# First expert's tokens found by counting and taken by one-hot products, in place of a sort and an indirect gather

## The chip, the cores and the metric

The kernel runs on one core of one Trainium2 chip, in float32. What counts is the device time of one execution in microseconds (us). Times within the trace are us from the start of the span of one profiled execution.

## The reference

Two layers over 512 latent tokens of width 1024 (with 256 context tokens that only the first layer's attention reads). Layer 0 mixes by attention, layer 1 by a gated short convolution; each then has an expert-choice mixture of 16 experts, which is where the change sits:

```python
def ec_moe(h, w_router, w_gate, w_up, w_down):
    b, n, d = h.shape
    cap = EC_CAPACITY * n // N_EXPERTS               # 2 * 512 // 16 = 64
    logits = jnp.einsum('bnd,de->ben', h, w_router, preferred_element_type=jnp.float32)
    aff = jax.nn.softmax(logits, axis=1)             # over the experts
    g, idx = lax.top_k(aff, cap)                     # each expert takes its 64 best tokens
    xs = jax.vmap(lambda hb, ib: hb[ib])(h, idx)
    a = jnp.einsum('becd,edf->becf', xs, w_gate)
    u = jnp.einsum('becd,edf->becf', xs, w_up)
    y = jnp.einsum('becf,efd->becd', jax.nn.silu(a) * u, w_down) * g[..., None].astype(h.dtype)
    return jax.vmap(lambda yb, ib: jnp.zeros((n, d), yb.dtype).at[ib.reshape(-1)].add(yb.reshape(-1, d)))(y, idx)
```

`h` is the token row, normalised and modulated by a scale and a shift; the result is multiplied by a gate row and added to the residual stream.

## The kernel before, in words

Each engine has one program in order; semaphores tie them together. `P` is 128, tokens stand in four tiles of 128 (`XT`), `acc` holds the residual stream (tokens on the partitions).

**Mixer end and router** (`mixer_out` on TensorE; `router_part` on VectorE and ScalarE). TensorE writes the mixer's output product tile by tile (L1010) and between the products turns finished rows (L1023), forms router logits (L1034, L1043) and turns the softmaxed weights `aff` so that experts stand on 16 partitions (`gates_T`, L1065). VectorE adds the product to the stream (`add_mix`, L1988 and L1991), copies turned rows (L1999), computes the softmax (`gates`, `weigh`, last instruction L2015) and copies the turned weights into `affT` (L2019). Then it picks the 64 best tokens of every expert by rounds of 8 (`best`: L2028, L2029, L2031), 8 rounds for tokens 0 to 255, and 8 for tokens 256 to 511. The first eight lie beside products; the second eight follow the last softmax. Both lists are merged (L2089 to L2092), the row numbers are turned to one slot per partition (L1130), and VectorE writes `row_no` (L2094), `row_f` and `gate_e`. ScalarE meanwhile stores the normalised rows to DRAM (`xn_rows`, L1511).

**Experts** (`experts`). GpSimd fetches the rows of an expert by an indirect DMA (L2331) into `xs`. TensorE turns them (`rows_T`, L1143), VectorE modulates them into `xsT` (`modulate_first` with L2116 for expert 0, `modulate` for the others) and `halves` multiplies with the weights (L1163): for each expert gate, up, down, each in two halves of 2 MB. I call such a half a chunk; chunk n = 0 to 95 in the order of use, chunks 0 to 5 being expert 0. Between the chunks TensorE turns the hidden rows (L1208) and spreads the result of the expert before back over the tokens by one-hot products (L1173), which VectorE adds (L2142). TensorE's `keep_clock` (L1059) is a product that nothing reads.

**Weights.** SyncE loads the chunks in order into a ring of 11 places; the place of chunk n is reloaded once TensorE has used it (`used`, `half_used`). One chunk of expert 0, `ASIDE` = 3, has no place in the ring: its four quarters lie in rooms that are free only then (`gate_mix`, `ada_part`, `pick` with `tok_ids`, and `y_s` with `affT`), loaded by `load_aside` (L523, L525). `RING` is the list of all other chunks, so the twelfth load onwards waits for the use of chunks 0, 1, 2, 4, 5, 6 and so on. Three of the first reloads come in pieces (L501, L503). SyncE issues in order: the last eighth of the chunk aside waits for the lists and for expert 0's gather before the reloads start. In layer 0 the bias row of the next mixer is loaded into `gate_mix` (L420) once the chunk aside has been used, and VectorE's `take_gate_rows` (L1645) waits for it.

**Around it.** In layer 0 TensorE also collects two modulation sums between the softmax and the first expert (`ada_collect`, L668 and L671), which VectorE's `ada_take` needs; in layer 1 `gate_sum` (L658) makes the gate row.

## Time and profile before

| | us |
|---|---|
| median of 3 runs (1556.73, 1559.84, 1559.65) | 1559.65 |
| span of the profiled execution | 1558.9 |
| TensorE matmul busy | 1481.5 (95%) |
| VectorE busy | 668.7 (43%) |
| ScalarE busy | 230.9 (15%) |
| GpSimd busy | 80.9 (5%) |
| bytes moved | 504.96 MB, mean 324 GB/s |

For the profiled execution only the span, from the first to the last instruction, is shown; what lies around it is in the runs alone, and the median is 0.75 us above the span. A busy share is an average over stages that are limited by different things, so the stages have to be looked at one by one. A product of float32 leaves two records in the trace.

### The profile page before, as it was taken

The numbers are of one execution on the slowest core, as the hardware profiler recorded it, in microseconds if no ns is written. First come the engines' busy times: TensorE is split into PE (matmuls) and PEld (weight loads), VectorE is DVE, ScalarE is ACT, GpSimd is POOL, SyncE is SP. The second block draws the span as 40 slices with busy tenths as digits, with TensorE's granted clock in tenths as the row PEclk, the third lists the DMA queues.
The fourth block names the chain that finished last, engine by engine and source line by source line (L and its number), as shares of the span: only waits on it lengthen the run. The fifth ranks groups of instructions, "written<-read, shape, count | busy, mean of one in ns | idle before, by whom it ended". The sixth has DMA issues, their size and how long they took to land.

```text
span 1558.9 us, 16161 instructions
## 1 busy us (share of the span) xinstructions
PE 1481.5 (95%) x6748; PEld 687.0 (44%) x6748; DVE 668.7 (43%) x1147; ACT 230.9 (15%) x416; POOL 80.9 (5%) x72
## 2 busy tenths in 40 slices
PE   7999999999899999999889999999899999998897
PEld 4555655554333333333222688854333333332232
DVE  2568777433723232322222778734423223232223
ACT  2134344333300000000000300014100000000000
POOL 0010010000000000000000033000000000000000
PEclk9999999999999999999999999999999999999999
DMA  9953221497699999999999913472899999999996
GB/s 322 380 179 126 87 76 54 178 381 331 237 364 425 428 425 428 426 428 427 425 429 427 387 72 111 162 276 113 307 414 427 427 426 427 426 427 427 427 427 292
DMA packets 70321, 504.96 MB, mean 324 GB/s; under 512 B 8319, under 2 KB 18782, under 8 KB 42346
## 3 DMA queue, kind: packets, MB, share of 16 engines
q1 hardware_dynamic: 66346, 490.83, 77.1%
q0 software_dynamic: 2752, 8.92, 1.6%
q10 hardware_dynamic: 1152, 4.19, 0.7%
q8 instruction: 54, 0.88, 0.2%
q14 instruction: 17, 0.14, 0.0%
HBM read 497.62 MB, written 6.29 MB: 323 GB/s over the span
## 4 chain that ended last, share of the span: by engine, by line
PE 72%; DMA 20%; DVE 6%; issue 1%; ACT 1%; SPq 1%; DVEq 0%; ACTq 0%; POOLq 0%
PE ps L1163 30%; DMA work<-in_exp_w_up_dram 12%; PE ps L1256 9%; PE ps L1010 7%; DMA ring<-in_exp_w_up_dram 6%; PE ps L1173 5%; PE ps L917 3%; PE ps L876 2%; PE ps L821 2%; PE ps L708 2%; PE ps L817 2%; PE ps L880 1%; PE ps L903 1%; PE ps L1208 1%; DMA ring<-in_ada_w_dram 1%; PE ps L1143 1%
## 5 line engine op out<-in xcount | busy, mean ns | idle before, releaser
L1163 PE MATMUL ps<-ring,small 128*64 128x512 f32 x1648 | 368.3, 595 | 16.0 <-DMA ring<-in_exp_w_gate_dram 11.2
L1163 PE MATMUL ps<-work,small 128*64 128x512 f32 x1392 | 312.0, 595 | 15.6 <-DMA work<-in_exp_w_gate_dram 12.0
L2142 DVE TENSOR_TENSOR work<-ps,work 128x1024 f32<-128x1024 f32 x120 | 141.3, 1219 | 309.4 <-PE ps L1173 309.4
L1163 PEld LDWEIGHTS ps<-ring,small 128*64 128x64 f32 x1648 | 115.0, 137 | 260.4 <-issue 227.3
L1163 PEld LDWEIGHTS ps<-work,small 128*64 128x64 f32 x1392 | 96.7, 137 | 222.6 <-issue 189.2
L1173 PE MATMUL ps<-small 64*128 64x512 f32 x480 | 127.4, 628 | 0.0
L2152 DVE TENSOR_TENSOR small<-small,ps 128x512 f32<-128x512 f32 x32 | 22.0, 687 | 175.3 <-issue 150.1
L1540 ACT ACTIVATE small<-ps 128x512 f32<-128x512 f32 x32 | 19.1, 598 | 505.8 <-PE ps L1163 505.8
L2331 POOL DMA_INDIRECT small<-xn_rows,row_no x32 | 31.1, 972 | 985.9 <-PE ps L1143 683.2
L2161 DVE SCALAR_TENSOR_TENSOR small<-ps,gate_e,gate_ffn 128x512 f32<-128x512 f32 x32 | 24.0, 750 | 129.0 <-PE ps L1163 129.0
L1544 ACT ACTIVATE small<-ps 128x512 f32<-128x512 f32 x32 | 19.1, 598 | 345.2 <-PE ps L1208 345.2
L1256 PE MATMUL ps<-ring 128*128 128x256 f32 x288 | 65.3, 380 | 0.6 <-DVE ring L2183 0.6
L1256 PE MATMUL ps<-ring,work 128*128 128x256 f32 x288 | 65.2, 379 | 0.0
L1010 PE MATMUL ps<-ring 128*128 128x512 f32 x128 | 59.4, 602 | 0.8 <-ACT ring L1428 0.8
L1010 PE MATMUL ps<-ring,work 128*128 128x512 f32 x128 | 59.4, 602 | 0.6 <-DVE work L2259 0.6
L1173 PEld LDWEIGHTS ps<-small 64*128 64x128 f32 x480 | 38.7, 185 | 47.1 <-issue 40.1
L1256 PEld LDWEIGHTS ps<-ring 128*128 128x128 f32 x288 | 54.4, 190 | 8.6 <-issue 1.2
L1256 PEld LDWEIGHTS ps<-ring,work 128*128 128x128 f32 x288 | 54.6, 190 | 7.8 <-DVE work L2232 0.5
L817 PE MATMUL ps<-work 128*128 128x512 f32 x96 | 45.3, 616 | 4.0 <-DVE work L1773 3.2
L876 PE MATMUL ps<-work 128*128 128x384 f32 x128 | 44.3, 489 | 0.6 <-issue 0.6
L1888 DVE TENSOR_REDUCE stat<-ps 128x1 f32<-128x768 f32 x32 | 30.5, 953 | 26.1 <-PE ps L880 26.1
L708 PE MATMUL ps<-ring 128*128 128x512 f32 x80 | 37.9, 607 | 0.0
(322 smaller groups left out, 1418.2 us busy)
## 6 DMA issues: line engine op xcount, KB each, us to landing
ring<-in_exp_w_down_dram SPq DMA_DIRECT2D x37, 2048.0 KB, 36.3
ring<-in_exp_w_up_dram SPq DMA_DIRECT2D x32, 2048.0 KB, 28.7
ring<-in_exp_w_gate_dram SPq DMA_DIRECT2D x31, 2048.0 KB, 36.6
work<-in_exp_w_gate_dram SPq DMA_DIRECT2D x29, 2048.0 KB, 32.3
work<-in_exp_w_up_dram SPq DMA_DIRECT2D x28, 2048.0 KB, 38.2
work<-in_exp_w_down_dram SPq DMA_DIRECT2D x27, 2048.0 KB, 31.4
ring<-in_ada_w_dram SPq DMA_DIRECT2D x34, 1024.0 KB, 8.2
ring<-in_ada_w_dram SPq DMA_DIRECT2D x4, 2048.0 KB, 8.0
```

Source lines behind the costliest of these rows:

```text
L708: last = mm(PS[:, c, :], w_in[:, m, c * P:(c + 1) * P], hT[:, m, CX:KEYS], start=m == 0, stop=m == KC - 1)
L817: last = mm(PS[:, b, :], kvlT[:, q, (s - XT) * P:(s - XT + 1) * P], w_kvb[:, q, n * BANK:(n + 1) * BANK], start=q == 0, stop=q == KVC - 1)
L821: last = mm(PS[:, b, 0:2 * QK], qlT[:, q, s * P:(s + 1) * P], w_qb[:, q, n * 2 * QK:(n + 1) * 2 * QK], start=q == 0, stop=q == QC - 1)
L876: mm(PS[:, 2 * j + h, 0:SCR], qT[:, j, t * P:(t + 1) * P], kT[:, j, h * SCR:(h + 1) * SCR], start=True, stop=False)
L917: last = mm(PS[:, 6, j * 2 * P:(j + 1) * 2 * P], kv[:, q, 256 * j + NOPE:256 * j + NOPE + VD], pT[j][:, q, m * 2 * P:(m + 1) * 2 * P], sta ...
L1010: last = mm(PS[:, 2 * (t % 2) + h, :], mixT[L][:, k, t * P:(t + 1) * P], w_out[L][h][:, k, :], start=k == 0, stop=k == KC - 1)
L1163: last = mm(PS[64 * h:64 * h + 64, bank, :], lhsT[:, m * P + 64 * j:m * P + 64 * j + 64], aside[m][h] if n == ASIDE else slot_rows[sl][:, ...
L1173: last = mm(PS[:, 4 + 2 * (t % 2) + h, :], pick[64 * h:64 * h + 64, t * P:(t + 1) * P], y_s[64 * h:64 * h + 64, :], start=True, stop=True)
L1256: ins = mm(PS[:, bank_of(u, q), 0:T // 2], left[:, k, :], right[:, k, :], start=k == 0, stop=k == KC // 2 - 1)
L1888: own.link(v.tensor_reduce(stat[:, 66 + j:67 + j], PS[:, 2 * j:2 * j + 2, 0:SCR], AX.XY, ALU.max))
L2142: v.tensor_tensor(row, PS[:, b:b + 2, :], row, ALU.add).then_inc(added[L], 1)
L2331: g.indirect_dma_start(out=xs, out_offset=None, in_=xn_half, in_offset=bass.IndirectOffsetOnAxis(ap=row_no[:, e:e + 1], axis=0)).then_inc( ...
```

## The change

Expert 0's slots are no longer read off the sorted lists. For each token the changed kernel counts how many tokens have a greater weight for expert 0, plus the earlier ones with an equal weight (`count`, `count_own`, `first_rows`): `gates_T` also turns expert 0's column, broadcast to 128 partitions, so that every partition sees all the weights of a tile (`row_at`), and VectorE compares and sums them in one instruction. The count is the token's rank, that is its slot. One-hot matrices of rank against slot then give the 64 rows (`first_gather`, scaled by the root so that they are normalised) and the slot's gate and token number (`first_slots`) by products; ScalarE copies the rows to `xs`. The second eight rounds of `best` are split: one round ahead of `modulate_first`, seven behind it. The turning of the lists is moved between chunks 2 and 3 (`slots_turned`). The chunk aside becomes chunk 4, its last quarter is loaded whole by ScalarE's queue behind `slots_turned`, `rows_T(1)` is moved between chunks 4 and 5, `take_gate_rows` ahead of `modulate(1)`. `keep_clock` has 2 products per layer in place of 10 and 12, and GpSimd gathers from expert 1 on. Some small tensors share room.

```diff
-        aff = view(sb("aff", XT * E), 0, XT, E)
+        aff = view(sb("aff", XT * (E + 1)), 0, XT, E + 1)
+        earlier, slot_iota = sb("earlier", P), smal
+        above, rank = view(stat, 72, XT, 5), stat[:, 20:20 + XT]
...
-        ASIDE = 3
+        ASIDE = 4
...
+            sp.dma_start(earlier, tok_in[0:1, 0:P].to_broadcast([P, P])).then_inc(count_in, 16)
...
             def load_aside_rest(L):
 
                 sp.wait_ge(xn_st0[L], 16 * XT // 2)
                 sp.wait_ge(xn_st1[L], 16 * XT // 2)
-                load_aside(L, 2, None)
-                sp.wait_ge(slots_f, 2 * L + 1)
-                sp.wait_ge(xs_in0[L], 16)
-                load_aside(L, 3, 1)
+                load_aside(L, 2)
...
-            sp.wait_ge(part_ps[0], XT)
-            load_aside(0, 3, 0)
...
                 def gates_T(t):
                     pe.wait_ge(lg_aff, XT * L + t + 1)
-                    if t >= 1:
-                        pe.wait_ge(affT_sb[L], t)
-                    tr(PS[0:E, 7, 0:P], aff[:, t, :], ident).then_inc(affT_ps, 1)
+                    tr(row_at(t), aff[:, t, 0:1].to_broadcast([P, P]), ident).then_inc(affT_ps, 1)
+                    tr(gates_at(t), aff[:, t, 0:E], ident).then_inc(affT_ps, 1)
+
+                def first_gather():
+                    pe.wait_ge(slots_f, 4 * L + 1)
+                    for t in range(XT):
+                        for h in range(2):
+                            last = mm(PS[64 * h:64 * h + 64, 2, :], one_hot_r[:, t, :], acc[:, t, h * HALF:(h + 1) * HALF],
+                                      start=t == 0, stop=t == XT - 1)
+                    last.then_inc(slots_T, 1)
+
+                def first_slots():
+                    pe.wait_ge(slots_f, 4 * L + 2)
+                    for h in range(2):
+                        for t in range(XT):
+                            last = mm(PS[64 * h:64 * h + 64, 7, 0:E + 1], one_hot[:, t, :], aff[:, t, :], start=t == 0, stop=t == XT - 1)
+                    last.then_inc(slots_T, 1)
...
+                gates_T(2)
                 rows(3, 1)
                 logits(3, 1)
                 fold_logits(3)
-                gates_T(2)
                 gates_T(3)
+                keep_clock(2)
+                first_gather()
+                first_slots()
...
-                pe.wait_ge(sq, XT * (L + 1))
-                keep_clock((7, 8)[L])
-                for n in range(2):
-                    pe.wait_ge(slots_f, 2 * L + n + 1)
-                    tr(PS[:, (7, 0)[n], 0:E], lists[3 + n], ident[0:E, 0:E]).then_inc(slots_T, 1)
-
-                keep_clock((3, 4)[L])
...
+                def slots_turned():
+
+                    pe.wait_ge(silu_ok, E * L + 1)
+                    for n in range(2):
+                        pe.wait_ge(slots_f, 4 * L + n + 3)
+                        for h in range(2):
+                            last = mm(PS[64 * h:64 * h + 64, (7, 0)[n], 0:E], (slots_i, slots_v)[n], ident[0:E, 0:E], start=True, stop=True)
+                        last.then_inc(slots_T, 1)
...
-                    halves(1, xsT, 6 * e + 2)
-                    if e < E - 1:
+                    halves(1, xsT, 6 * e + 2, slots_turned if e == 0 else None)
+                    if 1 <= e < E - 1:
                         rows_T(e + 1)
...
-                    halves(2, hidT, 6 * e + 4)
+                    halves(2, hidT, 6 * e + 4, (lambda: rows_T(1)) if e == 0 else None)
...
             def experts(L):
+                act.wait_ge(slots_T, 4 * L + 1)
+                f(xs, PS[:, 2, :], ACT.Copy).then_inc(xs_first, 1)
                 for e in range(E):
                     act.wait_ge(used[L], 6 * e + 2)
                     if e >= 1:
                         act.wait_ge(hid_T[L], e)
                     f(hid, PS[:, 0, :], ACT.Silu).then_inc(silu_ok, 1)
+                    if e == 0:
+                        act.wait_ge(slots_T, 4 * L + 4)
+                        for room, h in ((y_s, 0), (aff_room, 1)):
+                            act.dma_start(room, aside_rows(L)[:, 3, h * BANK:(h + 1) * BANK]).then_inc(aside_in, 16)
...
+                def count(t, n, row, op, to):
+                    v.tensor_scalar(to[:, 0:row.shape[1]], row, aff[:, t, 0:1], None, op, ALU.add, accum_out=above[:, t, n:n + 1])
+
+                def count_own(t, row, to):
+                    count(t, 3, row, ALU.is_gt, to)
+                    return v.scalar_tensor_tensor(out=to[:, P:2 * P], in0=row, scalar=aff[:, t, 0:1], in1=earlier, op0=ALU.is_equal, op1=ALU.mult,
+                                                  accum_out=above[:, t, 4:5])
+
+                def first_rows():
+                    own.link(v.tensor_reduce(rank, above, AX.X, ALU.add))
+                    for t in range(XT):
+                        last = v.tensor_scalar(one_hot_r[:, t, :], slot_iota, rank[:, t:t + 1], stat[:, 8 + t:9 + t], ALU.is_equal, ALU.mult)
+                    last.then_inc(slots_f, 1)
+                    v.tensor_tensor(one_hot, rank.unsqueeze(2).to_broadcast([P, XT, CAP]),
+                                    slot_iota.unsqueeze(1).to_broadcast([P, XT, CAP]), ALU.is_equal).then_inc(slots_f, 1)
+                    take_gates(XT - 1)
+                    dve.wait_ge(slots_T, 4 * L + 2)
+                    v.tensor_tensor(row_f[:, 0:1], PS[:, 7, E:E + 1], half_no, ALU.add)
+                    v.tensor_copy(gate_e[:, 0:1], PS[:, 7, 0:1])
...
                 take_parts(3)
+                count(2, 0, aff_rows, ALU.is_ge, tested)
                 root(3)
                 gates(3)
+                count_own(2, row_at(2), tested)
                 take_gates(2)
                 weigh(3)
-                take_gates(3)
-                best(1, 0, CAP // 8)
...
+                count(3, 0, aff_rows, ALU.is_ge, xT)
+                count(3, 1, row_at(2), ALU.is_ge, xT[:, 2 * P:3 * P])
+                dve.wait_ge(affT_ps, 2 * XT * (L + 1) - 1)
+                for t in range(3):
+                    count(t, 2, row_at(3), ALU.is_gt, xT[:, (3 + t) * P:(4 + t) * P])
+                own.link(count_own(3, row_at(3), xT[:, 6 * P:8 * P]))
+                first_rows()
+                best(0, 7, 8)
+                best(1, 0, 1)
...
+                modulate_first(L)
+                best(1, 1, CAP // 8)
...
+                    if e == 0 and L == 0:
+                        take_gate_rows(PAIRS)
                     if e < E - 1:
                         modulate(e + 1)
...
-                for e in range(E):
+                for e in range(1, E):
                     gather(e)
```

Order of TensorE from the last softmax to expert 0, layer 0 (a product `64x512` is half the array's columns). Before:

```order
L1065 MATMUL ps<-ident,aff 16x128 x2
L668 MATMUL ps<-ident,ada_part 128x128 x8
L671 MATMUL ps<-ada_part,ident 128x512 x2
L1059 MATMUL ps<-work,ident 128x512 x7
L1130 MATMUL ps<-ident,small 128x16 x2
L1059 MATMUL ps<-work,ident 128x512 x3
L1143 MATMUL ps<-ident,small 128x128 x4
L1163 MATMUL ps<-work,small 64x512 x24
L1163 MATMUL ps<-gate_mix,small 64x512 x2
```

The same place in the changed kernel (L1069 and L1070 are `gates_T`, L1076 `first_gather`, L1084 `first_slots`, L1174 `slots_turned`, L1195 the chunks, L1240 the turn of the hidden rows, L1164 `rows_T`):

```order
L1069 MATMUL ps<-ident,aff 128x128
L1070 MATMUL ps<-ident,aff 16x128
L1065 MATMUL ps<-work,ident 128x512 x2
L1076 MATMUL ps<-work,small 64x512 x8
L1084 MATMUL ps<-aff,small 64x17 x8
L674 MATMUL ps<-ident,ada_part 128x128 x8
L677 MATMUL ps<-ada_part,ident 128x512 x2
L1164 MATMUL ps<-ident,small 128x128 x4
L1195 MATMUL ps<-work,small 64x512 x24
L1174 MATMUL ps<-ident,small 64x16 x4
L1195 MATMUL ps<-ring,small 64x512 x8
L1240 MATMUL ps<-ident,small 128x128 x4
```

Sixteen products stand ahead of the sums (L674, L677) that stood first; the turn of the lists has gone behind 24 products of the chunks, and the quarter of the chunk aside in `affT` is used after the turn of the hidden rows.

Order of VectorE in the changed kernel, layer 0, from the last comparisons to the first round behind `modulate_first` (L2072 and L2076 are the counts, L2082 and L2084 the one-hot matrices, L2021 `modulate_first`):

```order
L2072 TENSOR_SCALAR small,stat<-ps,aff 128x128 x5
L2076 SCALAR_TENSOR_TENSOR small,stat<-ps,aff,earlier 128x128
L2080 TENSOR_REDUCE stat<-stat 128x4
L2082 TENSOR_SCALAR small<-smal,stat 128x64 x4
L2084 TENSOR_TENSOR small<-stat,smal 128x256
L2065 COPY affT<-ps 16x128
...
L2021 TENSOR_SCALAR small<-ps,scl0f,mod0f 128x64 x8
L2098 MAX small<-affT 16x8
L2099 MAX_INDEX small<-small,affT 16x8
L2101 MATCH_REPLACE affT<-small,affT 16x256
```

Before, 24 instructions of the eight rounds stood where the first four rows now stand (the rounds' rows L2028, L2029, L2031).

Order of ScalarE in the changed kernel behind the store of the last rows (L1569 is the copy of expert 0's rows, L1574 the silu, L1578 the quarter of the chunk aside, L1582 the copy of the turned hidden rows):

```order
L1569 ACTIVATE small<-ps 128x512
L1574 ACT_TABLE_LOAD
L1574 ACTIVATE small<-ps 128x512
L1578 DMA small<-in_exp_w_down_dram 128x512
L1578 DMA affT<-in_exp_w_down_dram 128x512
L1582 ACTIVATE small<-ps 128x512
```

The two loads were SyncE's (L525) and stood ahead of the reloads; the list's turn now stands ahead of them.

## Rows read from the trace of the kernel before

**Rows 1.** Lines by shape, PE's expert products on `ring`: busy, mean ns, idle before.

```profile
L1163 PE MATMUL ps<-ring,small 128*64 128x512 f32 x1648 | 368.3, 595 | 16.0 <-DMA ring<-in_exp_w_gate_dram 11.2 <-DMA ring<-in_exp_w_up_dram 3.8 <-ACT small L1544 0.7
```

**Rows 2.** Windows: us; busy of PE, PEld, DVE, ACT, POOL; granted clock; DMA share; GB/s.

```profile
434.00:440.00 6.00, 6.00 (x30) 2.01 (x28) 0.00 (x0) 0.60 (x1) 0.00 (x0) 1.00 0.98 350
450.00:456.00 6.00, 6.00 (x32) 2.00 (x30) 0.66 (x2) 0.00 (x0) 0.00 (x0) 1.00 1.01 351
560.00:620.00 60.00, 60.00 (x278) 20.61 (x276) 16.45 (x19) 2.85 (x5) 1.89 (x2) 1.00 1.01 427
```

**Rows 3.** Timeline, layer 0, last mixer product to expert 0: start, duration, engine, line.

```profile
405.00 1.96 PE L1010 MATMUL ps<-ring 128*128 128x512 f32 x4
412.39 0.23 DVE L2015 TENSOR_SCALAR aff<-probs,stat 128x16 f32<-128x16 f32 x1
412.89 1.94 PE L668 MATMUL ps<-ident,ada_part 128*128 128x128 f32 x8
413.41 0.42 DVE L2028 MAX8 small<-affT 16x8 f32<-16x256 f32 x1
...
424.72 0.21 DVE L2089 TENSOR_SCALAR small<-small 16x128 f32<-16x128 uint32 x1
...
430.38 0.75 PE L1143 MATMUL ps<-ident,small 128*128 128x128 f32 x4
430.88 2.10 DVE L2116 TENSOR_SCALAR small<-ps,scl0f,mod0f 128x64 f32<-128x64 f32 x8 [4.06 <-PE ps L1143]
431.40 0.95 POOL L2331 DMA_INDIRECT small<-xn_rows,row_no x1 [3.46 <-PE ps L1143]
```

**Rows 4.** Timeline, layer 1, the same stretch.

```profile
1094.45 0.23 DVE L2015 TENSOR_SCALAR aff<-probs,stat 128x16 f32<-128x16 f32 x1
1095.06 1.97 PE L658 MATMUL ps<-gate_mix,ones 128*64 128x512 f32 x4
1114.12 7.09 PE L1163 MATMUL ps<-ring,small 128*64 128x512 f32 x32 [0.40 <-DVE small L2116]
```

**Rows 5.** Windows at the clock's changes, layer 0 (columns as in rows 2).

```profile
412.00:415.50 3.50, 2.82 (x11) 2.23 (x12) 2.74 (x13) 2.48 (x4) 0.00 (x0) 0.51 0.98 421
415.50:424.00 8.50, 7.42 (x18) 3.00 (x16) 7.92 (x29) 0.00 (x0) 0.00 (x0) 1.00 1.00 388
425.50:429.00 3.50, 3.50 (x6) 1.77 (x7) 1.15 (x11) 0.00 (x0) 1.12 (x1) 0.53 0.14 20
```

**Rows 6.** Timeline, layer 0: first reload, bias row's load, VectorE waiting for it.

```profile
432.64 2.04 SPq L501 DMA_DIRECT2D work<-in_exp_w_gate_dram  x3
445.52 0.33 SPq L420 DMA_DIRECT2D gate_mix<-in_ada_b_dram  x1
...
455.34 1.29 DVE L1645 TENSOR_TENSOR gate_mix<-ps,gate_mix 128x512 f32<-128x512 f32 x2 [7.74 <-DMA gate_mix<-in_ada_b_dram]
```

**Rows 7.** DMA issues: queue, KB each, median us from issue to landing.

```profile
small<-in_exp_w_up_dram SPq DMA_DIRECT2D x2, 256.0 KB, 12.5
small<-xn_rows,row_no POOLq DMA_INDIRECT x32, 8.3
affT<-in_exp_w_up_dram SPq DMA_DIRECT2D x2, 256.0 KB, 2.7
```

**Rows 8.** Source L2331, the gathers: fastest, median, slowest landing.

```profile
DMA to landing us min/median/max: 3.4/8.3/9.7
```

**Rows 9.** Lines by shape: prices of single instructions (busy, mean ns).

```profile
L2003 DVE COPY small<-ps 128x128 f32<-128x128 f32 x8 | 2.3, 286 | 0.5 <-PE ps L1034 0.3
L1043 PEld LDWEIGHTS ps<-fold,small 128*128 128x128 f32 x16 | 2.9, 189 | 4.2 <-issue 2.3 <-DVE small L2003 1.9
L1435 ACT ACTIVATION_READ_ACCUMULATOR work<-ps,stat,smal 128x1 f32 x32 | 6.4, 201 | 0.0
```

**Rows 10.** Chain that ended last, layer 0: start, us, four chunks and the next four.

```profile
431.52 13.98 PE ps L1163 x64
447.77 13.95 PE ps L1163 x64
```

More of the change, by code:

```diff
@@ L102, in build @@
         cond_T = view(sb("cond_T", KC * 32), 0, KC, 32)
-        eps, half_no = sb("eps", 1), sb("half_no", 1)
-        ones = sb("ones", 1)
+        columns = sb("columns", 5)
+        eps, half_no, ones, cst, gqk = (columns[:, n:n + 1] for n in range(5))
         ada_both = sb("ada_part", 2 * BANK)
@@ L268, in build @@
         xT, xnt = view(small, 0, D), view(small, D, D)
-        hid, y_s, pick, tok_ids, xs, xsT = (view(small, n * BANK, BANK) for n in range(6))
+        xs, xsT, pick, tok_ids, y_s, hid = (view(small, n * BANK, BANK) for n in range(6))
         hidT = hid
@@ L1974, in _, with modulate_first @@
                 pair(i)
+            def modulate_first(L):
+                A, B = scl[L][1], modv[L][1]
+                for q in range(4):
+                    dve.wait_ge(xs_T[L], 1 + (q >= 1))
+                    for h in range(2):
+                        k, cols = 4 * h + q, slice(q * P + h * CAP, q * P + (h + 1) * CAP)
+                        last = v.tensor_scalar(xsT[:, cols], PS[:, 3 if q else 2, cols], A[:, k, 0:1], B[:, 0, k, 0:1], ALU.mult, ALU.add)
+                    last.then_inc(xs_mod[L], 1)
             def router_part(L):
                 A = scl[L][1]
-                rows_v, rows_f, rows_d, slots_i, slots_v, tops, numbers = lists
-                rows_m = rows_d
                 top_v = [tops[:, n * CAP:(n + 1) * CAP] for n in range(2)]
@@ L2031, in best @@
                             own.link(v.match_replace(now, top, now, -1.0))
[L2033 to L2039 removed]
+                if L == 0:
+                    dve.wait_ge(count_in, 16)
+                    v.memset(above, 0.0)
+                    v.tensor_scalar(slot_iota, earlier[:, 0:CAP], 0.5, None, ALU.mult)
+                    own.link(v.tensor_tensor(tested[:, 0:P], earlier, ident, ALU.mult))
+                    own.link(v.tensor_reduce(aff[:, 0, E:E + 1], tested[:, 0:P], AX.X, ALU.add))
+                    for t in range(1, XT):
+                        v.tensor_scalar(aff[:, t, E:E + 1], aff[:, 0, E:E + 1], float(2 * P * t), None, ALU.add)
+                    own.link(v.tensor_scalar(earlier, earlier, aff[:, 0, E:E + 1], None, ALU.is_lt))
                 dve.wait_ge(cst_ps, 2 * L + 1)
```

139 lines of the change are left out of this document (73 added, 66 removed).

## Prediction

> **What bounds the kernel now.** I read the products' waits first, then the DMA windows, then the two stretches from the last mixer product to expert 0, then the landing times. On TensorE the chunks' products wait in the main for weights [rows 1]: the reader should see 11.2 and 3.8 of 16.0 us. The windows say why: from the first experts on, the DMA engines are full, 427 GB/s at a share of 1.01 [rows 2]. A chunk (2.097 MB) takes 4.9 us to load and 3.5 us to use (64 records, four chunks, in 13.98 us [rows 10]). TensorE therefore eats its lead and then goes at the pace of the loads. So the end of each expert stage is set by when the reloads begin, what they move, and every pause in them; time saved on TensorE is worth something only if it reaches the DMA engines.
>
> The reloads begin just behind expert 0's first products: 431.52 and 432.64 in layer 0, 1114.12 and, by the same 1.12, 1115.24 in layer 1 [rows 4, 6, 10]. Before that, the last softmax is done at 412.62 and 1094.68 [rows 3, 4], then come eight rounds of the sort, the lists, and the gather. In those 19 us the engines finish the prefetch and fall to 20 GB/s [rows 5]. This gap is what the change attacks.
>
> **The start of expert 0, layer 0.** Removed: the eight rounds, the lists' turn, the gather. Added, in order:
> - Three counts ahead of the last softmax. A copy of 128x128 takes 0.29 us on VectorE [rows 9]; part hides in the wait for the exponent. I take 0.7: the softmax ends at 413.3.
> - The row's turn, 0.4, then five counts at 0.29 with their accumulators, 1.6; sum 0.2; four one-hot matrices at 0.26 (eight in 2.10 us [rows 3]), 1.05. Ready at 416.55. Bounds for the counts: the copy's 0.29, and 0.49 with a separate read of 0.20, which is what ScalarE pays for it [rows 9]. I stay near the copy, which is the same engine.
> - TensorE waits meanwhile: the clock fell to 1.2 GHz (granted 0.51) after 5 us of sparse work and came back after some 3 us of closed work [rows 5]. I let it return at 416.5; the two `keep_clock` products end at 416.9.
> - `first_gather`: eight products as those of a chunk, 0.44 each, 3.5: 420.4. `first_slots`: eight tiny ones; 16 weight loads at 0.19 would be 3.0 us if bare, 0.5 if hidden [rows 9]; 1.1 by the half-width loads, nearer the lower end: 421.5.
> - The modulation sums, before hidden beside the sort, now lie on the path: eight turns took 1.94 at half clock [rows 3], so 0.9, and two full products 1.7: 424.1.
> - From the turns to the first product 1.14 as now (430.38 to 431.52), and 0.25 for `ada_take`: **425.5, 6.0 us earlier**.
>
> **Layer 1.** The same 8.9 us behind 1094.68, then `gate_sum` 0.9 (1.97 at half clock [rows 4]) and VectorE's addition and first modulation, estimated at 1.4: **1105.9, 8.2 earlier**. The counts of earlier tiles, the set-up of `earlier` and ScalarE's copy cost nothing: VectorE waits for products there, and the sums cover the copy; without that cover the copy would cost 0.6.
>
> **What the DMA engines keep of it.** Call S the new start. SyncE's loads of two quarters of the chunk aside now wait for the sums (`ada_sum`) or for `gate_mm`: 1 MB, 2.5 us, which ran in the gap, ends at S + 2, about when the first piece is free. The reloads flow from 427.6 and 1107.9 instead of 433.1 and 1115.75 (from issue to flow I take half a microsecond, an estimate, on both sides): 5.5 and 7.8 earlier. Then:
> - The last quarter of the chunk aside, 0.5 MB, leaves the gap for the stream: 1.2. So does expert 1's gather, 1.0 (windows with small rows move 351 in place of 427 GB/s [rows 2]).
> - TensorE reaches `slots_turned` at S + 10.5. Seven rounds behind `modulate_first` (S + 1.5) at 1.41 us a round (eight from 413.41 to 424.72 [rows 3]), and the merge, 1.0, end at S + 12.4: a wait of 2. ScalarE issues its two loads at S + 13.5.
> - These land late. A gather of the same 256 KB in the same 2 KB rows takes 3.4 us on idle engines and 8.3 among reloads [rows 8, 7]: 4.9 more, a chunk's own time. Bounds for both parts: 2.7 us (the issue into idle engines [rows 7]) and 2.7 + 2 x 4.9 = 12.5, which is also what such a quarter took in a full queue [rows 7]. I take 11.2, since a reload in pieces runs beside the second part: S + 24.7. Chunk 4 could have started at S + 19 (chunk 3 at S + 16.65, and 2.35 to the next as in 447.77 [rows 10]).
> - TensorE stands 6 us; the clock falls, and chunk 4 loses 1.65 at the lower level [rows 5]. It ends at S + 29.8; `rows_T(1)` 0.7; chunk 5 ends at S + 34.0 and frees a place; its load flows at S + 34.5.
> - Meanwhile the ring has only chunks 0 to 3 to reload: 22.9 us (two in pieces at 350 GB/s [rows 2], 6.0 each, one whole, one in halves) and 2.2 of extras. The queue is dry at S + 27. Chunk 4 is aside and frees nothing.
>
> So the fifth reload flows at 460.0 (layer 0) and 1140.4. Before, by the same count from 433.1 and 1115.75 (three reloads 17.0; in layer 0 3.0 for the bias row, the tokens' table and a gather, in layer 1 1.8; then chunk 4's place in halves, 6.0), it flowed at 459.1 and 1140.5. The pause takes up bias, table and gather, so both sides hold the same bytes there. Behind it the stream is closed in both kernels. Layer 0 loses 0.9, layer 1 gains 0.1: **+0.8 us** on the span of 1558.9. The median of the runs is 0.75 above that span; added to the median, 1560.5. Saved microseconds thus come back as a pause.
>
> **Rivals.**
> - *The aside parts land in time* (under 5.5 us). Speaks for it: 2.7 us alone, another queue. Against: the gathers at 8.3. Then no pause in layer 1, 5.7 gained; in layer 0, `take_gate_rows` now stands ahead of `modulate(1)` and waits for a bias row that needed 9.8 us from its issue at 445.52 to 455.3 [rows 6]; that costs 0.7 of 3.4. Together 8.4 faster: 1551.2.
> - *Late landing, but the clock holds.* Chunk 4 loses nothing; layer 0 gains 0.8, layer 1 1.7: 1557.1.
> - *The landing is later still* (the slower side): each of the aside's rows waits for a row of the ring and one of the gather. At 15.0 us the fifth reload is 3.8 later per layer: +8.4, 1568. It decides from 12.4 us on, where the loss passes 0.2%.
> - *Counting is dearer.* With 0.2 us more for each of ten accumulator reads, less the 0.05 I took, each layer is 1.5 later: 1563.5. The Trainium skill (VectorE: DVE Perf Modes, "Two Vector instructions with no wait between them") says that an instruction which also writes its accumulator out is two instructions. No row of this trace shows it on VectorE; with ScalarE's 0.20 us for that read it is this case.
> - *The change doesn't do what it says*: if the one-hot path still ended behind the sort's third or later round, the gain at the start would vanish; its first product needs none of the sort's results, so I leave this under the cases above.
>
> **How the numbers follow.** 0.2%, 3.1 us, is about what a measurement tells from no change here. Chances: forecast 0.44 (0.34 within, 0.05 on either side); in time 0.20, faster; clock holds 0.14 (0.08 faster, 0.06 within); later still 0.15, slower; counting dearer 0.07, slower. Together faster 0.33, within 0.40, slower 0.27. The range runs from just above the first rival to between the last two: 1552 to 1566. The forecast alone: 1557.5 to 1563.5.
>
> **What the new profile should show.** Expert 0's first product near 425.5 and 1105.9; a wait of 2 us ahead of the lists' turn; the aside parts landing about 11 us from issue; TensorE idle some 6 us ahead of chunk 4 with the granted clock down behind it; DMA windows that sag between S + 27 and S + 34. The forecast is wrong if chunk 4 starts by S + 20, if the stream has no such sag, or if the start is later than S by over 2 us.

## The result, and the profile after

The median is 1566.5 us (1565.0 to 1566.8) beside 1558.35 for the kernel before on the same chip (four runs of it now): ratio 1.0054, 95% interval 1.0042 to 1.0065. The change makes the kernel 8.1 us slower. The forecast was 1560.5, a loss of 0.8 that a measurement could not tell from none; the result is 6 us above it and 0.5 us outside its range.

The profiled execution has a span of 1564.4, 5.4 above that of before. Where it went is read stage by stage, from the mixer's last product to the end of chunk 95. Layer 0: 406.97 to 867.24 before (460.3 us), 403.19 to 868.72 after (465.5). Layer 1: 1089.76 to 1548.74 before (459.0), 1091.48 to 1554.19 after (462.7). So 5.3 and 3.7 us are lost behind the two routers. The attention in front happened to end 3.8 us earlier in this execution than in the profiled one of before; I put that down to scatter, since it ends between 402.5 and 407.4 in the profiles of the thirteen changed versions, and compare times from the mixer's end.

The start of expert 0 in layer 0 answers to rows 3. These are pieces of the chain that ended last: start, us, what.

```profile
408.15 0.27 DVE small L2072 x2
...
409.28 0.47 PE ps L1069
409.75 0.21 PE ps L1070
409.96 3.41 PE ps L1065 x4
413.38 3.81 PE ps L1076 x16
417.18 0.70 PE ps L1084 x16
```

A count (L2072) with its accumulator's read is 0.27 us. The two `keep_clock` products take 3.41, since they run at the lower clock (granted 0.50 from 409.9 to 413.4); `first_gather` takes 3.81, `first_slots` 0.70. Expert 0 starts at 421.78, 18.6 us behind the mixer's last product where it was 24.6: **6.0 earlier**, as forecast. In layer 1 it is 17.1 in place of 24.4, 7.3 earlier (forecast 8.2).

```profile
1107.30 0.69 DVE L2181 TENSOR_TENSOR gate_ffn<-ps,gate_ffn 128x512 f32<-128x512 f32 x1
1107.90 1.34 DVE L2021 TENSOR_SCALAR small<-ps,scl1f,mod1f 128x64 f32<-128x64 f32 x5
...
1108.54 0.65 PE L1195 MATMUL ps<-ring,small 128*64 128x512 f32 x2 [2.29 <-DVE small L2021]
```

The timeline of layer 1 shows the missing 0.9: TensorE stands 2.29 us ahead of chunk 0, since two rounds of the sort stand ahead of VectorE's addition (L2181).

What then becomes of the lead is in the same chain, from the turned lists to chunk 6 of layer 0, and one row of layer 1:

```profile
434.02 0.42 PE ps L1174 x8
434.47 0.37 ACTq L1578
434.87 12.22 DMA affT<-in_exp_w_down_dram
447.09 0.14 issue
447.23 5.69 PE ps L1195 x16
452.94 4.37 DMA gate_mix<-in_ada_b_dram
457.33 1.29 DVE gate_mix L1683 x2
...
460.00 6.22 PE ps L1195 x27
...
1121.60 12.81 DMA affT<-in_exp_w_down_dram
```

Read it as three delays in a row. The last part of the quarter needs 12.2 us (12.8 in layer 1) from its issue. Chunk 4 then takes 5.7 in place of 3.65, at the lower clock. Behind it the bias row is issued, and since `take_gate_rows` now stands ahead of `modulate(1)`, TensorE waits a second time, now for that row, until 460.00.

The windows show what the DMA engines make of it (columns as in rows 2):

```profile
441.00:447.00 6.00, 0.00 (x0) 0.00 (x0) 0.00 (x0) 0.00 (x0) 0.00 (x0) 0.51 1.04 424
447.00:454.00 7.00, 6.77 (x23) 2.46 (x25) 0.00 (x0) 0.00 (x0) 0.78 (x2) 0.69 0.06 23
454.00:460.00 6.00, 3.17 (x16) 0.86 (x12) 2.63 (x5) 0.00 (x0) 1.37 (x2) 1.00 0.91 246
460.00:464.00 4.00, 4.00 (x20) 1.43 (x22) 1.00 (x2) 0.00 (x0) 0.00 (x0) 1.00 0.94 393
464.00:466.00 2.00, 2.00 (x12) 0.64 (x10) 0.00 (x0) 0.00 (x0) 0.00 (x0) 1.00 0.87 188
...
1134.00:1141.00 7.00, 6.46 (x24) 2.48 (x26) 0.68 (x1) 0.00 (x0) 1.08 (x2) 0.76 0.09 34
1141.00:1146.00 5.00, 5.00 (x26) 1.72 (x24) 1.85 (x4) 0.00 (x0) 1.31 (x2) 1.00 0.64 162
1146.00:1152.00 6.00, 6.00 (x30) 1.98 (x26) 0.00 (x0) 0.60 (x1) 0.00 (x0) 1.00 0.98 407
```

TensorE is idle and at the lower of its two levels, 1.2 GHz (granted 0.51), while the queues finish what they hold; then the queues are empty (23 and 34 GB/s); then small rows go at 246 and 162. Layer 0 has a second dip at 464.

**A ledger.** Call a DMA time lost that the engines would have needed at 427 GB/s [rows 2] for bytes that they did not move: in a window of length w at g GB/s, w x (1 - g / 427). Two windows per layer do, 28 us from the mixer's end and the 52 behind them. The same windows of the kernel before, then of the changed kernel:

```profile
407.00:435.00 28.00, 21.00 (x70) 10.03 (x72) 19.53 (x78) 6.29 (x11) 2.07 (x2) 0.88 0.74 272
435.00:487.00 52.00, 51.13 (x239) 17.91 (x237) 12.18 (x16) 2.39 (x4) 3.37 (x4) 1.00 1.01 411
1089.80:1117.80 28.00, 21.48 (x68) 8.91 (x70) 18.81 (x71) 6.28 (x11) 1.94 (x2) 0.88 0.70 256
1117.80:1169.80 52.00, 51.13 (x238) 17.90 (x236) 11.07 (x14) 2.39 (x4) 3.35 (x4) 1.00 1.01 411
```

```profile
403.20:431.20 28.00, 23.25 (x114) 10.05 (x114) 21.15 (x94) 7.50 (x13) 0.00 (x0) 0.88 0.83 310
431.20:483.20 52.00, 38.98 (x176) 13.59 (x174) 14.48 (x30) 1.79 (x3) 4.23 (x5) 0.90 0.86 338
1091.50:1119.50 28.00, 21.83 (x110) 8.41 (x108) 21.87 (x92) 7.48 (x13) 0.00 (x0) 0.94 0.83 307
1119.50:1171.50 52.00, 41.70 (x192) 15.00 (x194) 12.68 (x24) 1.79 (x3) 4.34 (x5) 0.93 0.85 346
```

Layer 0 lost 10.2 and 1.9 before, 7.7 and 10.8 after; layer 1 11.2 and 1.9 before, 7.9 and 9.9 after (18.6 and 17.7 in all after, with the windows' edges to a hundredth; below a layer's loss is meant so). The first gap is 2.5 to 3.3 us shorter, the new pause 8 to 9 us longer. The two layers lose 6.4 and 4.7 us more, where their stages grew by 5.3 and 3.7, so the ledger gives the result to about 1 us. The later profiles bear it out within the same: over all fourteen, the stage's length less its lost time is 446.5 to 448.4 in layer 0 and 444.1 to 445.7 in layer 1.

### The profile page after: what moved, and what is told of

Same layout as the page of the kernel before. It is cut to its first block, busy times and chain, and to the rows that moved or that the text cites. A ratio compares the mean times of both kernels' runs of the same rounds, so it can differ in the third digit from the quotient of the medians.

```text
span 1564.4 us, 16359 instructions
## 1 busy us (share of the span) xinstructions
PE 1473.0 (94%) x6796; PEld 683.3 (44%) x6796; DVE 684.0 (44%) x1247; ACT 231.6 (15%) x418; POOL 78.7 (5%) x70
## 4 chain that ended last, share of the span: by engine, by line
PE 71%; DMA 21%; DVE 6%; issue 1%; ACT 1%; SPq 0%; ACTq 0%; DVEq 0%
PE ps L1195 28%; DMA work<-in_exp_w_up_dram 12%; PE ps L1288 9%; PE ps L1016 7%; DMA ring<-in_exp_w_up_dram 6%; PE ps L1205 5%; PE ps L923 3%; PE ps L882 2%; PE ps L714 2%; PE ps L827 2%; PE ps L823 2%; DMA affT<-in_exp_w_down_dram 2%; PE ps L886 1%; PE ps L909 1%; PE ps L1240 1%; PE ps L1164 1%
## 5 line engine op out<-in xcount | busy, mean ns | idle before, releaser
L1195 PE MATMUL ps<-ring,small 128*64 128x512 f32 x1648 | 368.4, 595 | 18.0 <-DMA ring<-in_exp_w_gate_dram 9.1
L1195 PE MATMUL ps<-work,small 128*64 128x512 f32 x1392 | 312.1, 595 | 13.1 <-DMA work<-in_exp_w_gate_dram 10.1
L1195 PEld LDWEIGHTS ps<-ring,small 128*64 128x64 f32 x1648 | 114.8, 137 | 261.7 <-issue 224.8
L1195 PEld LDWEIGHTS ps<-work,small 128*64 128x64 f32 x1392 | 96.7, 137 | 219.0 <-issue 189.0
L1574 ACT ACTIVATE small<-ps 128x512 f32<-128x512 f32 x32 | 19.1, 597 | 495.1 <-PE ps L1195 495.1
L1582 ACT ACTIVATE small<-ps 128x512 f32<-128x512 f32 x32 | 19.1, 598 | 349.6 <-PE ps L1240 349.6
```

Of the source, the lines that this page charges most:

```text
L1195: last = mm(PS[64 * h:64 * h + 64, bank, :], lhsT[:, m * P + 64 * j:m * P + 64 * j + 64], aside[m][h] if n == ASIDE else slot_rows[sl][:, ...
```

## The experiments

Theory A: the late quarter delays chunk 5's end, no place comes free, and the stream pauses. Rival B: the small rows (table, bias, gathers) make the loss by themselves. Rival C: the counting and the new start are the loss. Smaller questions follow: what makes the quarter late, what the clock costs, what the moved gate rows cost. `S` is again the start of expert 0's first product, in each execution its own. Times are medians of 4 to 12 runs, and each ratio is taken against the kernel before on the same chip. Stages are read from one profiled execution of each version, which can lie some us off its median: 1566.4 beside 1560.7 with the quarter first, 1571.0 beside 1566.6 with the gate rows moved, 1560.3 beside 1563.6 with ScalarE's queue again. In the diffs, `count_in` is a semaphore that is free after the set-up.

**Take the wait away.**

```diff
-                                    pe.wait_ge(aside_in, 16 * 5 * (L + 1))
+                                    pe.wait_ge(aside_in, 16 * 3 * (L + 1))
-                                          aside[m][h] if n == ASIDE else slot_rows[sl][...],
+                                          aside[m % 3][h] if n == ASIDE else slot_rows[sl][...],
...
+                    if e == 0:
+                        dve.wait_ge(count_in, 16 + 32 * (L + 1))
                     dve.wait_ge(used[L], 6 * e + 6)
```

> The last quarter of chunk 4 is multiplied with the rooms of the first quarter, which are long filled, and nobody on TensorE waits for ScalarE's two loads; they still run, and VectorE waits for them ahead of its write to y_s. So an eighth of the product of one chunk per layer is computed with other weights. Theory A (the late quarter makes the pause in the reloads): chunk 4 starts at S + 19 in place of S + 25.5, ends at S + 22.5, chunk 5 ends at S + 26.7, its place is reloaded without a pause in layer 1 (8 us earlier, about 8 us off the time); in layer 0 VectorE's wait for the bias row ahead of modulate(1) gives some 4 of the 8 back: about 1554 beside 1566.5. Rival B (what the stream loses comes from its small rows, the tables, the bias row and the gathers, whenever chunk 5 ends): no more than 3 us off, 1563.5 or above. Rival C (counting and the new start are themselves the loss): no change at all.

Measured: 1554.45 us, ratio 0.9976 (0.9962 to 0.9990). Chunk 4 starts at S + 18.5, chunk 5 ends at S + 26.4 and S + 27.2. Layer 1's loss falls from 17.7 to 9.6, layer 0's only from 18.6 to 14.9, where chunk 6 waits for the bias row until S + 33.1. The windows behind the first 28 us, layers 0 and 1:

```profile
430.89:482.89 52.00, 42.03 (x194) 14.49 (x192) 14.66 (x31) 1.79 (x3) 4.23 (x5) 0.93 0.91 369
1115.57:1167.57 52.00, 48.52 (x228) 17.07 (x230) 13.40 (x25) 2.39 (x4) 4.10 (x5) 1.00 1.00 410
```

Theory A stands in both layers, and the time is within 1 us of what it gave; B and C fall as the main loss: counting, one-hot products and every small row are still there.

**What makes the quarter late.** Two versions, each seen in one profiled execution only, take a neighbour of the transfer away. First the gather:

```diff
                 pool.wait_ge(slots_ready, L + 1)
+                pool.wait_ge(aside_in, 16 * 5 * (L + 1))
                 for e in range(1, E):
```

> As the changed kernel, but GpSimd holds expert 1's gather until the quarter has landed. Theory A (each queue takes its turn, so every transfer beside the quarter delays it): without the gather's 256 KB the two parts land 1 to 3 us earlier, at 9.5 to 11.5 from the issue in place of 12.2 to 12.8. Rival (the reload alone delays it): 12 to 12.8 as before. The time is no measure, since the gather itself is late and chunk 5 waits for it.

Then the reload of chunk 2's place:

```diff
                         sp.wait_ge(used[L], place_before(n) + 1)
+                    if n == RING[SLOTS + 2]:
+                        sp.wait_ge(aside_in, 16 * 5 * (L + 1))
                     load_chunk(L, n)
```

> As the changed kernel, but SyncE holds the reload of chunk 2's place, and so the next ones, until ScalarE's quarter has landed. Theory A: only the rest of chunk 1's place and the gather stand beside it: the second part lands 3.5 to 5 us from its issue, by S + 18, chunk 4 starts at S + 19; the stream has a gap of 2 to 3 us there in place of the one of 9 later: near 1560. Rival E (2 KB rows on that queue are slow in themselves): 9 us or more.

The source view of ScalarE's two loads (L1578), first with the change as it is, then with the gather held:

```profile
DMA to landing us min/median/max: 9.5/11.1/12.8
```

```profile
DMA to landing us min/median/max: 8.2/10.4/12.0
```

Without the gather the last part lands 11.6 and 12.0 us from its issue, only 0.6 to 0.8 earlier: less than I expected. With the reload held, the timeline of layer 0 (S = 423.25) gives the landing by the reload that waits for it:

```profile
436.34 0.95 ACTq L1580 DMA_DIRECT2D affT<-in_exp_w_down_dram  x1
...
440.21 0.33 SPq L525 DMA_DIRECT2D work<-in_exp_w_up_dram  x1
```

It landed within 3.9 us (3.5 in layer 1), on the same queue, in the same 2 KB rows, beside the gather. So neither the rows nor the queue are slow in themselves: the reload beside them makes 12.2 out of 3.9. The packets of the changed kernel from 438 to 442 show how: packets, MB, share of the 16 engines' time, first of SyncE's queue, then of ScalarE's.

```profile
q1 hardware_dynamic: 98, 1.18, 69.8%
q10 hardware_dynamic: 99, 0.20, 13.0%
```

In these 4 us the two queues move one packet for one (97 and 101 in layer 1, from 1125 to 1129). By these shares a packet of 2 KB takes 0.08 us and one of the reload 0.46 on average. The two parts of the quarter are 256 packets of 2 KB, 16 for each engine; 16 times both is 8.6 us, an estimate from these rows. In the 3 us behind the issue (434.4 to 437.7) only SyncE's packets moved. Together that is 11.9, near the 12.6 us from the first issue (434.47) to the last landing (447.09). With the reload held, the same packets had the engines almost to themselves (436.34 to 440.21):

```profile
q10 hardware_dynamic: 288, 0.52, 44.1%
```

The Trainium skill ("DMA: Bandwidth & Descriptors", section "Queues, rings and completion order") says that each DMA engine takes turns between the queues, a packet at a time. The trace agrees, with 98 packets beside 99, as the profile counts them: a queue with rows of 2 KB stood against one with rows of 8 and 16 KB (two or four weight rows per partition) and got as many packets, but 0.20 MB beside 1.18. The turns of a single engine are not shown.

The execution with the reload held (1561.7 us) also holds the rest of the story: layer 1, with a gap of 2 us at S + 15 in place of 9 later, loses 11.3 (after: 17.7); layer 0 loses 18.6 as before, with chunk 6 at S + 36.0 behind the bias row.

**SyncE issues the quarter**, ahead of that reload.

```diff
-                        for room, h in ((y_s, 0), (aff_room, 1)):
-                            act.dma_start(room, aside_rows(L)[...]).then_inc(aside_in, 16)
...
+                    if n == RING[SLOTS + 2]:
+                        sp.wait_ge(slots_T, 4 * L + 4)
+                        for room, h in ((y_s, 0), (aff_room, 1)):
+                            sp.dma_start(room, aside_rows(L)[...]).then_inc(aside_in, 16)
                     load_chunk(L, n)
```

> SyncE in place of ScalarE issues the two parts of the quarter, once the lists are turned, ahead of the reload of chunk 2's place (which waits for that, from S + 10.5 to S + 12.7). Theory A (the parts are late because 4 MB of reloads stand ahead of and beside them): they land within 3 to 5.5 us, by S + 18; chunk 4 starts at S + 19, the clock holds, no pause: as in the run without the wait, about 1554.5. Rival E (they are late through their own small rows of 2 KB, whatever queue they are on): 9 us and more from the issue, chunk 4 at S + 22 or later, 1560 or above. Rival F (holding the reload back opens a gap of 2 us per layer at S + 12): 1558.

Measured: 1560.7 us, ratio 1.0014 (1.0003 to 1.0025). Chunk 4 starts at S + 20.2 and S + 18.5 and takes 3.65. Layer 1 loses 12.7. Layer 0 loses 19.2, and its chain says why:

```profile
446.68 3.68 PE ps L1199 x16
450.36 0.02 issue
450.38 9.33 DMA gate_mix<-in_ada_b_dram
459.71 0.02 issue
459.73 1.29 DVE gate_mix L1683 x2
```

Of the 12 us expected, half came. The bias row, issued into a full stream, takes 9.33 us in place of 4.37, and in layer 0 the wait that stood hidden behind the first pause is now the pause.

**take_gate_rows behind modulate(1)**, alone and with the quarter first.

```diff
-                    if e == 0 and L == 0:
-                        take_gate_rows(PAIRS)
                     if e < E - 1:
                         modulate(e + 1)
+                    if e == 0 and L == 0:
+                        take_gate_rows(PAIRS)
```

> take_gate_rows in layer 0 goes back behind modulate(1). Theory A: TensorE's second stall of layer 0 (2.83 us, up to 460.00) goes, chunk 6's place is free 2.8 us earlier, and since the stream is thin at 464 to 466 about 2 us reach the end: 1564.5. Layer 1 is unchanged. Rival B: the bias row is on the path anyway (pick_rows, spread_tile or the tokens' table need it next) and the time moves by less than 0.5.

> The quarter ahead of chunk 2's place on SyncE's queue, and take_gate_rows behind modulate(1). Alone the first had layer 0's chunk 6 wait for the bias row until S + 35.9, and the second was worth nothing as long as the quarter was late. Theory A (the bias row is the second pause, hidden behind the first): chunk 6 of layer 0 starts at S + 29, some 5 of the 6.6 us that the stream lost there in the run with the quarter first come back, 1555.5. Rival: layer 0's stream is thin from the bias row, the table and the gather themselves: 1560.

Alone: 1566.6 us, ratio 1.0045 (1.0032 to 1.0058), nothing that can be told from the changed kernel; layer 0's loss is 17.7 beside 18.6. The 2 us expected of it do not show in the time. In its one profile the window behind the first 28 us of layer 0 does lose 2.0 less, but the first 28 us lose 1.1 more, and layer 1, which the edit leaves alone, loses 19.2 beside 17.7: scatter of this size hides what the edit is worth there. With the quarter first: 1554.6 us, ratio 0.9967 (0.9954 to 0.9980), 6 below the run with the quarter first alone (7 by the ratios), and layer 0 loses 10.9 in place of 19.2. The same edit is worth nothing that can be told or 6 us, by what stands in front of it.

**The clock.** Products that nothing reads, ahead of the wait for the quarter; fourteen, then six.

```diff
                                 if m == 0:
+                                    for _ in range(14):
+                                        mm(PS[:, 2, :], ident, acc[:, 0, 0:BANK], start=True, stop=True)
                                     pe.wait_ge(aside_in, 16 * 5 * (L + 1))
```

> Fourteen products that nothing reads (identity by the residual stream, into bank 2) ahead of TensorE's wait for the quarter, 6.2 us at 0.44 each, so that TensorE is idle for about one of the 7.6 us. The quarter lands as late as before. Theory A: the granted clock stays up, chunk 4 takes 3.5 in place of 5.6 (layer 0) and 5.1 (layer 1), chunk 5 ends 2.1 and 1.6 earlier, and all of it reaches the stream, which is dry there: 3.7 us off, about 1562.8. Rival B (the pause is set by small rows): under 1 us. Rival D (the clock falls as well with these products, or chunk 4 takes long for another reason): chunk 4 still takes over 5 us, no change.

> The same as the fourteen products, with six. In that run one such product took some 0.86 us, not 0.44, since it fills the whole array where a chunk's product fills half of it: fourteen held chunk 4 back to S + 32.4, though it then took 3.65 at the full clock. Six take 5.2 and end before the quarter lands at S + 25.4. Theory A: chunk 4 takes 3.65 in place of 5.7 and 5.1, chunk 5 ends 2.0 and 1.4 earlier, all of it reaches the dry stream: 1563.1. Rival: the clock's part is no loss to the stream, 1566.

I had the size of the fourteen wrong: 1578.0 us, ratio 1.0121 (1.0105 to 1.0138). They fill the whole array (128*128), and took 14.0 us in place of 6.2, as the row of their 28 records in layer 0 tells:

```profile
L1190 PE MATMUL ps<-work,ident 128*128 128x512 f32 x28 | 14.0, 662 | 0.7 <-ACT small L1584 0.7
```

Chunk 4 starts at S + 32.4, and chunk 5 ends at S + 40.4, 5.0 and 5.1 later than in the changed kernel; the time is 11.5 more (10.4 by the ratios). So theory A got a test from the other side: all that chunk 5 is late reaches the end. With six products the clock stands at 1.00 when chunk 4 starts, and chunk 4 takes 3.65 in both layers, and yet the time is 1566.9, ratio 1.0054 (1.0041 to 1.0068). In layer 0 chunk 5 ends 1.9 earlier (S + 33.5), but chunk 6 still waits for the bias row (S + 36.8), and the loss is 19.1. In layer 1 the quarter took 13.6 in this execution (S + 26.6), and chunk 5 ended 0.7 earlier. So the clock costs about what it was said to cost on TensorE (5.7 and 5.1 us for chunk 4 beside 3.65); as long as the other waits stand, the time shows nothing of it.

**Wait by the quarter.**

```diff
-                                if m == 0:
-                                    pe.wait_ge(aside_in, 16 * 5 * (L + 1))
+                                if m in (0, 3):
+                                    pe.wait_ge(*((aside_in, 48 * (L + 1)), (count_in, 16 + 32 * (L + 1)))[m // 3])
...
-                            act.dma_start(room, aside_rows(L)[...]).then_inc(aside_in, 16)
+                            act.dma_start(room, aside_rows(L)[...]).then_inc(count_in, 16)
```

> As the changed kernel, but TensorE waits for the quarter of chunk 4 only ahead of its last quarter. The quarter lands as late as before (S + 25.4 and S + 25.9). Theory A: the first three quarters run from S + 18.5 to S + 21.2, the wait is 4.3 us, chunk 4 ends at S + 26.6 in place of S + 31 and chunk 5 at S + 30.8 in place of S + 35.4; the pause in the stream is 4.5 us shorter in either layer; in layer 0 the bias row takes some of it: 1558. Rival B (the stream's own small rows make the pause): 1564 or above.

Measured: 1564.2 us, ratio 1.0037 (1.0023 to 1.0051), 2.3 below the changed kernel where 8.5 were expected. In layer 0 chunk 5 ends at S + 32.2, in layer 1 only at S + 34.4. Windows of layer 1, in which expert 0 starts at 1106.75 (columns as in rows 2):

```profile
1128.00:1131.00 3.00, 0.08 (x2) 0.00 (x0) 0.00 (x0) 0.00 (x0) 0.00 (x0) 1.00 1.03 414
1131.00:1134.00 3.00, 0.77 (x2) 0.30 (x4) 0.00 (x0) 0.00 (x0) 0.00 (x0) 0.69 0.50 206
1134.00:1137.00 3.00, 3.00 (x10) 1.03 (x8) 0.69 (x1) 0.00 (x0) 1.14 (x3) 0.50 0.04 11
```

TensorE stands from 1128 to 1133, the quarter lands 13.4 us from its issue, and the clock falls as the products come back, so that the last quarter of chunk 4 and most of chunk 5 run at 1.2 GHz.

**The quarter behind the reload, on the same queue.** This version also has the gate rows behind and waits by the quarter.

```diff
                     load_chunk(L, n)
+                    if n == RING[SLOTS + 2]:
+                        sp.wait_ge(slots_T, 4 * L + 4)
+                        for room, h in ((y_s, 0), (aff_room, 1)):
+                            sp.dma_start(room, aside_rows(L)[...]).then_inc(count_in, 16)
```

> SyncE issues the quarter behind the reload of chunk 2's place (so nothing is held back), TensorE waits for it by the quarter, take_gate_rows is behind modulate(1). Theory A (a queue works off its loads in order, and SyncE's queue holds 3 MB ahead of the quarter at S + 13): the quarter lands at S + 19 to S + 21, ahead of the need at S + 21.2; chunk 5 starts at S + 25 behind expert 1's gather; no gap at S + 12 as with the reload held back: 1554. Rival G (queue engines share between reloads, gather and quarter whatever the order): quarter at S + 24 or later, 1558 or above.

And the same with one part undone, ScalarE's queue again:

> The version at 1551.6 us with one part undone: ScalarE issues the quarter again, at the same time (S + 12.7 and S + 13.1). Theory A (the place in the queue decides): it lands at S + 25.3 in place of S + 22.0, chunk 4 ends at S + 26.5 to S + 28.4 as in the run that waits by the quarter, and only layer 0's bias row is out of the way: 1561 to 1563. Rival (waiting by the quarter and the moved gate rows did it, whichever queue): 1553.

Measured: 1551.6 us, ratio **0.9961** (0.9947 to 0.9974), the fastest here: 6.8 below the kernel before, 14.9 below the changed one. The layers lose 9.2 and 11.7. Undone: 1563.6 us, ratio 1.0028 (1.0016 to 1.0040), losses 13.8 and 15.2. The quarter's landing in the faster one, from the chain of layer 0:

```profile
433.96 0.33 SPq L538
434.29 0.04 issue
434.33 8.96 DMA affT<-in_exp_w_down_dram
443.28 0.04 issue
443.33 1.08 PE ps L1199 x4
```

9.0 us, S + 22.0, is a little later than the S + 19 to 21 expected: even in one queue the reload and the quarter overlap in part (the reload landed at S + 20.5). It leaves TensorE waiting for under 1 us. The queue alone moves the time by 12 us by the medians and 10 by the ratios, with the same bytes, rows and issue times; the runs on SyncE's queue lie between 1550.2 and 1556.6, those on ScalarE's between 1559.0 and 1565.0.

**Two rounds of the sort behind the first modulation, in layer 1**, on top of that version.

```diff
-                best(0, 7, 8)
-                best(1, 0, 1)
                 if L == 0:
+                    best(0, 7, 8)
+                    best(1, 0, 1)
...
                 modulate_first(L)
+                if L == 1:
+                    best(0, 7, 8)
+                    best(1, 0, 1)
                 best(1, 1, CAP // 8)
```

> The version at 1551.6 us, and in layer 1 the two rounds of the sort that stood ahead of VectorE's addition to the gate row and of modulate_first go behind them. Theory H (the start is 2 us earlier and the reloads with it): S of layer 1 is 15.3 behind the mixer's last product in place of 17.1; the lists come at the same moment, so the quarter and the gather come 2 us later as seen from S; the stream is not dry before S + 27, so about 1.5 of it stay: 1550.2. Rival: the quarter and expert 1's gather set chunk 5's end, which does not move, and the early start comes back as a pause: 1551.6.

Measured: 1553.5 us, ratio 0.9959 (0.9945 to 0.9972), no change that can be told from 1551.6 and 0.9961. Expert 0 of layer 1 starts 15.6 us behind the mixer in place of 18.2 (17.0 to 18.0 in the other versions), and the first 28 us lose 6.1 in place of 8.5; but TensorE now waits for the lists ahead of chunk 3 (S + 15.2), chunk 5 ends at S + 31.7, and the 52 us behind lose 6.7 in place of 3.3. The rival's mechanism held. It is the change's own story once more, in small: an earlier start, with the lists at the old time, comes back as a pause.

## Why the prediction was wrong

What held, by its own steps:
- The reading of what bounds the kernel held, and the ledger turns it into a number, to about 1 us a layer.
- The start of layer 0 came out at 6.0 earlier as worked out; that of layer 1 missed by 0.9. Moved to the old mixer's end, `first_gather` starts at 417.15 (forecast 416.9), takes 3.8 (3.5), the slots take 0.7 (1.1).
- Counting was not dearer. The Trainium skill ("VectorE: DVE Perf Modes", "Two Vector instructions with no wait between them") has such an instruction as two, and the trace agrees: a DVE_READ_ACCUMULATOR of 0.08 stands behind each count. But one count after the other is 0.27 us with it, so the rival's 0.2 each is not there.
- The wait of 2 us at the turn of the lists was 1.7, the issue at S + 12.7 and S + 13.1 where S + 13.5 stood, the queues were dry at S + 27 (the last landing was at 448.62, S + 26.8). TensorE stood 7.6 where 6 were forecast, the clock fell, and the windows sag as said.

What failed is the return of the stream. The prediction had the fifth reload 0.9 later than before in layer 0 and 0.1 earlier in layer 1. By its landing, counted from the mixer's end, it was later by 4.4 (465.81 before, 466.48 after, the mixer 3.8 earlier) and by 3.4 (1146.82 and 1151.94, the mixer 1.7 later): an error of 3.5 us in each layer. Its terms:
1. **The landing and the clock.** The landing was taken as 11.2, "since a reload in pieces runs beside the second part"; it was 12.2 and 12.8, from an issue 0.4 earlier. Chunk 4 lost 2.1 and 1.5 us to the clock, not 1.65. Together chunk 5 ended at S + 35.4 in layer 0 and S + 35.3 in layer 1, not S + 34.0: 1.4. In layer 1 the start itself was 0.9 later than forecast: 2.2.
2. **From issue to flow.** Half a microsecond was estimated "on both sides", but the second restart is on one side only. The fifth reload, 2 MB at 5.4 us by that count, landed 9.3 us from its issue in layer 0 and 8.0 in layer 1, where the table and the gather (issued only when chunk 4 had ended) still ran beside it. So the pause did not take up bias, table and gather as the prediction had it; they came at its end and ran on into the reload. This is 3.9 and 2.6. The greater part seems to lie in the restart: with the reload held, a whole 2 MB chunk issued into queues as good as dry took 8.0 and 8.6 us too, with only the end of a gather beside it. How much the small rows add to that, no run tells apart.
3. Against that, the kernel before was 1.8 and 1.4 later than my count of it.

The sums are 1.4 + 3.9 - 1.8 = 3.5 and 2.2 + 2.6 - 1.4 = 3.4. The rows for the restart, DMA issues of 2 MB in the changed kernel, layers 0 and 1 (queue, KB each, us from issue to landing):

```profile
ring<-in_exp_w_down_dram SPq DMA_DIRECT2D x1, 2048.0 KB, 9.3
```

```profile
work<-in_exp_w_down_dram SPq DMA_DIRECT2D x1, 2048.0 KB, 8.0
```

4. **The bias row in layer 0.** I costed the moved `take_gate_rows` only under the rival "in time" and at nothing in the forecast, yet TensorE stood 2.83 us for it up to 460.00. The layer lost 5.3 and not 4.4. The remaining 0.9 may be this wait, but that is not shown: moving the rows back alone took the layer's loss from 18.6 to 17.7 in one profile, in which layer 1 moved by 1.5 without any edit. Layer 1 has 0.3 left. The stages' sum, 9.0, stands beside 8.1 of the medians; the difference is within what single executions scatter.

Two of the rivals deserve a word. "Later still" was said to decide from 12.4 us on, and 12.2 and 12.8 is where it came out: the mechanism of the slower side was named, with a chance of 0.15, and its price (8.4 at 15.0 us) was put on the landing alone, where landing, restart and bias row share it. "In time" was costed at 1551.2 with a stall of 0.7 for the bias row in layer 0; the run without the wait gave 1554.5, and 6.7 us stood between chunk 5's end (S + 26.4) and chunk 6 (S + 33.1). The rows had said so: a bias row of 9.8 us in a full stream [rows 6]; I let too much of it be swallowed by TensorE's lead.

What stays open: the shares of the queues were seen by packet counts and landings, and no run varied the row size; what part of the slow restart is the small rows' and what the bias row's wait cost in the changed kernel itself are not told apart.

## What to carry to other kernels

Where a full stream of loads sets the pace, measure an edit by the load time that is lost until the stream is closed again, not by when the first product starts; an earlier start that leaves one late input behind only moves the hole, and each time the stream runs dry it costs the ramp again. A small load in small rows that something waits for did better here in the queue of the big ones, just ahead or behind in order, than on a queue beside them. When a wait is removed, look for the one that it hid: moving the gate rows was worth nothing that could be told while the quarter was late, and 6 us once it was not.

## What was not expected of the hardware

- The second of two transfers of 256 KB in 2 KB rows on ScalarE's queue took 12.1 to 13.6 us beside a reload on SyncE's, 11.6 to 12.0 without the gather, 3.5 to 3.9 with the reload held, and 9.0 on SyncE's own queue behind that reload (6.7 in one layer of the last version).
- Two busy queues shared the engines by packets, not by bytes: 98 and 99 packets in 4 us, 1.18 and 0.20 MB.
- 2 MB into a queue that was dry landed 8.0 to 9.3 us from the issue, though at 427 GB/s the bytes alone are 4.9 us.
- The clock falls not only in the long wait. In the run with the reload held it was 0.66 on average over the 5 us behind the turn of the lists (436 to 441), where TensorE had stood 1.73 us; chunk 3 took 5.35 us, and chunk 4 started at S + 20.2 in place of S + 18.5. Both values came up in many of the versions in which the quarter was not what chunk 4 waited for, in one layer or the other, which is a microsecond or two of scatter in each comparison of single profiles.
